# Latent attention's output computed transposed, its turn and product one slot later; rotated query turned during rv2

**Trace summary.** The page is one execution under the profiler, slowest core; times in us unless marked ns, Lnnn a source line. Parts: engine busy times, 40 slices in busy tenths (PEclk is TensorE's granted clock), DMA queues, the critical chain, the costliest instruction groups (busy, mean ns, idle before and its releaser), DMA issues.

```text
span 1170.8 us, 15935 instructions
## 1 busy us (share of the span) xinstructions
PE 1159.2 (99%) x5732; PEld 961.1 (82%) x5738; DVE 748.9 (64%) x1009; ACT 624.5 (53%) x969; POOL 64.2 (5%) x77
## 2 busy tenths in 40 slices
PE   8999999999999999999999999999999999999998
PEld 6787888888878888888898887788888888888887
DVE  5977656646585666655668778554745666556554
ACT  6687544445558655444456455466654455354444
POOL 3001000000000100000030042000000000000000
PEclk9999999999999999999999999999999999999999
DMA  8643555555555456555556555444665546555542
GB/s 291 187 138 125 167 192 186 191 184 193 152 157 162 160 182 195 182 193 183 180 182 210 167 163 168 121 122 127 171 192 180 183 145 204 191 186 190 187 156 106
DMA packets 95170, 203.44 MB, mean 174 GB/s; under 512 B 7885, under 2 KB 11109, under 8 KB 95120
## 3 DMA queue, kind: packets, MB, share of 16 engines
q1 hardware_dynamic: 93632, 199.61, 54.3%
q0 software_dynamic: 1184, 3.04, 0.9%
q10 hardware_dynamic: 304, 0.14, 0.0%
HBM read 201.70 MB, written 1.06 MB: 173 GB/s over the span
## 4 chain that ended last, share of the span: by engine, by line
PE 95%; DMA 2%; DVE 1%; ACT 1%; issue 0%; SPq 0%; POOL 0%; ACTq 0%
PE pair L717 17%; PE pair L719 17%; PE pair L718 17%; PE pair L827 8%; PE turn_ps L827 8%; PE pair L829 4%; PE turn_ps L829 4%; PE score L719 4%; PE score L718 4%; PE score L717 4%; PE turn_ps L745 3%; DMA raw<-in_w_in 1%; DMA raw<-in_attn_w_in 1%; PE score L1145 0%; PE score L1146 0%; DMA raw<-in_mlstm_w_in 0%
## 5 line engine op out<-in xcount | busy, mean ns | idle before, releaser
L1729 DVE TENSOR_TENSOR w_lo<-raw,w_hi 128x1024 fp32r<-128x1024 f32 (+2 forms) x380 | 455.7, 1224 | 189.7 <-ACT w_hi L1280 188.8
L1280 ACT ACTIVATE w_hi<-raw 128x1024 fp32r<-128x1024 f32 (+2 forms) x380 | 389.7, 1048 | 228.2 <-DMA raw<-in_mlp_w 65.3
L717 PE MATMUL pair<-w_hi,a_both 128*128 128x512 f32 (+3 forms) x544 | 218.6, 402 | 2.8 <-DVE a_both L1747 1.9
L719 PE MATMUL pair<-w_hi,a_both 128*128 128x512 f32 (+3 forms) x544 | 209.9, 386 | 0.0
L718 PE MATMUL pair<-w_lo,a_both 128*128 128x512 f32 (+3 forms) x544 | 209.2, 384 | 0.0
L827 PE MATMUL pair<-a_both,w_hi 128*128 128x512 f32 x384 | 143.5, 401 | 0.0
L827 PE MATMUL turn_ps<-a_both,w_hi 128*128 128x512 f32 x384 | 142.3, 398 | 0.0
L717 PEld LDWEIGHTS pair<-w_hi,a_both 128*128 128x128 f32 x544 | 102.3, 188 | 24.4 <-DVE a_both L1747 3.5
L719 PEld LDWEIGHTS pair<-w_hi,a_both 128*128 128x128 f32 x544 | 102.1, 188 | 20.9
L718 PEld LDWEIGHTS pair<-w_lo,a_both 128*128 128x128 f32 x544 | 102.5, 188 | 18.9 <-issue 1.2
L829 PE MATMUL pair<-a_both,w_lo 128*128 128x256 f32 x384 | 107.8, 281 | 0.0
(11 more groups left out here) (391 smaller groups left out, 1656.2 us busy)
## 6 DMA issues: line engine op xcount, KB each, us to landing
raw<-in_mlp_w SPq DMA_DIRECT2D x128, 512.0 KB, 3.5
raw<-in_w_in SPq DMA_DIRECT2D x64, 512.0 KB, 3.7
raw<-in_w_up SPq DMA_DIRECT2D x32, 512.0 KB, 3.6
raw<-in_w_down SPq DMA_DIRECT2D x32, 512.0 KB, 3.2
raw<-in_attn_w_in SPq DMA_DIRECT2D x24, 512.0 KB, 5.4
raw<-in_mlstm_w_in SPq DMA_DIRECT2D x24, 512.0 KB, 3.7
raw<-in_w_br SPq DMA_DIRECT2D x16, 512.0 KB, 4.5
raw<-in_attn_w_out SPq DMA_DIRECT2D x8, 512.0 KB, 3.7
```

Source lines behind the costliest of these rows:

```text
L717: pe.matmul(o, hi, whi, start=start, stop=False)
L719: return pe.matmul(o, lo, whi, start=False, stop=stop)
L1280: act.activation(w_hi[:, k % RING, 0:n], raw[:, k % RING, 0:n], ACT.Copy).then_inc(hi_ready, 1)
L1729: dve.tensor_tensor(w_lo[:, k % RING, 0:n], raw[:, k % RING, 0:n], w_hi[:, k % RING, 0:n], ALU.subtract).then_inc(lo_ready, 1)
```

**Timings so far.**

| | before |
|---|---|
| median of 3 runs | 1171.14 us (1170.56 to 1171.95) |
| profiled execution, its own time | 1172.54 us |
| span of its trace | 1170.8 us |
| PE busy | 1159.2 us (99%) |
| DVE busy | 748.9 us (64%) |
| ACT busy | 624.5 us (53%) |
| DMA | 203.44 MB, mean 174 GB/s |
| granted TensorE clock, mean of the run | 1.0 of full speed |
| chain that ended last | PE 95%, DMA 2%, DVE 1%, ACT 1% |

**Task.**

```python
cq = rms_norm(cq, q_lat_norm)
q = (cq @ w_uq).reshape(B, S, MLA_HEADS, MLA_QK_DIM)
ckv = rms_norm(ckv, kv_lat_norm)
kv = (ckv @ w_ukv).reshape(B, S, MLA_HEADS, MLA_NOPE_DIM + MLA_V_DIM)
...                                        # q, k normed, their last 64 values rotated
mo = causal_block_attention(q, k, v).reshape(B, S, MLA_V_W)
    # one block of 128 queries:
    #   s = (q @ k^T) * scale, masked with -1e30 above the diagonal
    #   pr = softmax(s, axis=-1);  mo = pr @ v
a_mla = mo @ w_bm
mixed = jax.nn.sigmoid(gr) * a_ret + jax.nn.sigmoid(gm) * a_mla
x = x + mixed @ w_o
```

**Modification.** Four things are done together.

- The product with the values takes the values as the stationary operand and the turned probabilities as the moving one, so its output has the value's features on the partitions and the tokens along the free axis (`lo_t`). One product is 256 columns wide and one 128, instead of three of 128. The four turns during br0 fall away; ScalarE and VectorE make the halves `a_hi` and `a_lo` straight from `lo_t`.
- The sum now belongs to the free axis of the output, so the probabilities are scaled ahead of their turn: VectorE multiplies `l_e` by the reciprocal, two instructions a head.
- The turn of the probabilities comes two slots behind the scores instead of one, and the product with the values three instead of two. `l_e` has three buffers instead of two.
- The turns of the rotated query (mqr0, mqr1) stand in slots 2 and 3 of rv2 instead of slot 0 of rv3, with VectorE's copies of them, and VectorE's `mla_k_rot` follows rv2.

```diff
@@ -238,15 +238,18 @@
...
     for name in ("mq", "mk"):
-        order.extend([(f"{name}n{b}", 1, 0) for b in range(4)])
-        order.extend([(f"{name}r{b}", 0, 1) for b in range(2)])
+        for b in range(4):
+            order.append((f"{name}n{b}", 1, 0))
+            if name == "mq" and b >= 2:
+                order.append((f"mqr{b - 2}", 0, 1))
+        if name == "mk":
+            order.extend([(f"mkr{b}", 0, 1) for b in range(2)])
     for h in range(MLA_H + 1):
         if h:
-            order.append((f"lv{h - 1}", 2, 0))
+            order.append((f"lv{h - 1}", 1, 0))
         if h < MLA_H:
...
     split("roT", pairs + pairs)
-    split("moT", pairs)
     split("pT", [2])
...
@@ -418,8 +421,8 @@
...
         flat_q = lq_sb[:, :, :, :].rearrange("p t h d -> p (t h d)")
-        lo_sb = flat_q[:, 0:TT * D].rearrange("p (t n) -> p t n", t=TT)
-        mix = lo_sb
+        lo_t = flat_q[:, 0:TT * D].rearrange("p (h s) -> p h s", s=S)
+        mix = flat_q[:, 0:TT * D].rearrange("p (t n) -> p t n", t=TT)
         KV = TT * MLA_H * (NOPE + P)
...
@@ -438,8 +441,8 @@
...
         gates = [gate_raw[:, n, :, :] for n in range(2)] + [work[:, n, :, :] for n in range(2)]
-        l_e = l_work[:, 0:2 * SCORE].rearrange("p (b n) -> p b n", b=2)
-        l_pt = l_work[:, 2 * SCORE:4 * SCORE].rearrange("p (b n) -> p b n", b=2)
+        l_e = l_work[:, 0:3 * SCORE].rearrange("p (b n) -> p b n", b=3)
+        l_pt = l_work[:, 3 * SCORE:5 * SCORE].rearrange("p (b n) -> p b n", b=2)
         with ExitStack() as ph:
...
@@ -607,7 +613,7 @@
...
                  "lat": (lat_hi, lat_lo, "q_lat_norm_2", 0), "roT": (b_hi, b_lo, "ret_norm_2", 0),
-                 "moT": (a_hi, a_lo, None, 0), "mixT": (b_hi, b_lo, None, 0), "pT": (p_hi, p_lo, None, 0)}
+                 "mixT": (b_hi, b_lo, None, 0), "pT": (p_hi, p_lo, None, 0)}
 
...
@@ -720,6 +726,9 @@
...
 
+                if source == "moT":
+                    pe.wait_ge(mo_lo, c // 2 + 1)
+                    return
                 name, j = turn_of(source, c)
...
@@ -1147,25 +1156,24 @@
...
             def mla_probs(h):
-                pe.wait_ge(l_exped, h + 1)
-                transposed(f"lp{h}", [l_e[:, h % 2, j * P:(j + 1) * P] for j in range(3)])
+                pe.wait_ge(l_scaled, h + 1)
+                transposed(f"lp{h}", [l_e[:, h % 3, j * P:(j + 1) * P] for j in (2, 0, 1)])
 
...
                 pe.wait_ge(turn_act, turn[f"lp{h}"]["act_end"])
-                v = [kv[:, tt, h, NOPE:] for tt in range(TT)]
-                pe.matmul(bank[:, 0:P], l_pt[:, h % 2, TALL], v[0], start=True, stop=True)
-                pe.matmul(bank[:, P:S], l_pt[:, h % 2, 0:P], v[0], start=True, stop=False)
-                pe.matmul(bank[:, P:S], l_pt[:, h % 2, P:S], v[1], start=False, stop=True).then_inc(turn_filled, 1)
+                pe.matmul(bank[:, 0:S], kv[:, 0, h, NOPE:], l_pt[:, h % 2, 0:S], start=True, stop=False)
+                pe.matmul(bank[:, P:S], kv[:, 1, h, NOPE:], l_pt[:, h % 2, S:SCORE], start=False, stop=True)\
+                    .then_inc(turn_filled, 1)
 
...
                     mla_score(n)
-                if n >= 2:
-                    mla_value(n - 2)
-                if 1 <= n <= MLA_H:
-                    mla_probs(n - 1)
+                if n >= 3:
+                    mla_value(n - 3)
+                if 2 <= n < MLA_H + 2:
+                    mla_probs(n - 2)
 
...
@@ -1187,11 +1195,10 @@
...
                 mla_turn("mq", "n", n)
+                if n >= 2:
+                    mla_turn("mq", "r", n - 2)
 
             def turns_k(n):
-                if n == 0:
-                    mla_turn("mq", "r", 0)
-                    mla_turn("mq", "r", 1)
                 mla_turn("mk", "n", n)
...
@@ -1201,7 +1208,7 @@
...
             dense("rg2", {n: (lambda n=n: mla_slot(4 + n)) for n in range(4)})
-            dense("rg3", {0: lambda: mla_slot(8), 1: lambda: mla_slot(9)})
+            dense("rg3", {n: (lambda n=n: mla_slot(8 + n)) for n in range(3)})
 
...
@@ -1211,10 +1218,7 @@
...
 
-            def mo_turn(c):
-                pe.wait_ge(turn_act, turn["lv7"]["act_end"])
-                transposed(f"moT.{c}", chunks_of(lo_sb, c, 2))
-            dense("br0", {2 * n + 1: (lambda n=n: mo_turn(2 * n)) for n in range(4)})
+            dense("br0")
             dense("br1")
...
@@ -1585,7 +1589,7 @@
...
                 for j, cols in enumerate((WIDE, TALL)):
-                    last = act.activation(l_e[:, b, cols], l_e[:, b, cols], ACT.Exp, bias=l_nm[:, b, j:j + 1],
+                    last = act.activation(l_e[:, h % 3, cols], l_e[:, h % 3, cols], ACT.Exp, bias=l_nm[:, b, j:j + 1],
                                           accum_out=l_sum[:, b, j:j + 1])
...
@@ -1596,18 +1600,15 @@
...
                 wait_turn(act, f"lv{h}")
-                act.wait_ge(l_reced, h + 1)
-                for tt in range(TT):
-                    act.activation(lo_sb[:, tt, h * P:(h + 1) * P], turn_bank(f"lv{h}")[:, tt * P:(tt + 1) * P],
-                                   ACT.Copy, scale=l_rec[:, h % 2, 1 - tt:2 - tt]).then_inc(turn_act, 1)
+                act.activation(lo_t[:, h, :], turn_bank(f"lv{h}")[:, 0:S], ACT.Copy).then_inc(turn_act, 1)
 
...
                     mla_exp(n - 1)
-                if n >= 2:
-                    mla_value(n - 2)
-                if 1 <= n <= MLA_H:
-                    mla_probs(n - 1)
+                if n >= 3:
+                    mla_value(n - 3)
+                if 2 <= n < MLA_H + 2:
+                    mla_probs(n - 2)
 
...
@@ -1667,7 +1668,7 @@
...
             empty_gate(2)
-            dense("rg3", {0: lambda: mla_slot(8), 1: lambda: mla_slot(9), 2: lambda: silu_gate(0),
+            dense("rg3", {0: lambda: mla_slot(8), 1: lambda: mla_slot(9), 2: lambda: (mla_slot(10), silu_gate(0)),
                           3: lambda: silu_gate(1)})
...
@@ -1679,7 +1680,14 @@
...
             empty("gr1", [gr[:, tt, HALF:D] for tt in range(TT)], ACT.Sigmoid, row_norm(5))
-            dense("br0", {2 * n + 1: (lambda n=n: split_turn(f"moT.{2 * n}")) for n in range(4)})
+            def split_mo(n):
+
+                wait_group(act, "gr1")
+                act.wait_ge(turn_act, turn["lv7"]["act_end"])
+                two = slice(2 * n, 2 * n + 2)
+                act.activation(a_hi[:, two, :], lo_t[:, two, :], ACT.Copy).then_inc(mo_hi, 1)
+
+            dense("br0", {2 * n + 1: (lambda n=n: split_mo(n)) for n in range(4)})
             dense("br1")
...
@@ -2283,19 +2291,22 @@
...
                 b = h % 2
-                if h >= 2:
-                    wait_turn(dve, f"lp{h - 2}")
-                dve.tensor_tensor(l_e[:, b, :], score[:, b, 0:SCORE], mask[:, :], ALU.add).then_inc(l_masked, 1)
+                if h >= 3:
+                    wait_turn(dve, f"lp{h - 3}")
+                dve.tensor_tensor(l_e[:, h % 3, :], score[:, b, 0:SCORE], mask[:, :], ALU.add).then_inc(l_masked, 1)
                 dve.wait_ge(l_masked, h + 1)
                 for j, cols in enumerate((WIDE, TALL)):
-                    last = dve.tensor_reduce(l_nm[:, b, j:j + 1], l_e[:, b, cols], AXIS, ALU.max, negate=True)
+                    last = dve.tensor_reduce(l_nm[:, b, j:j + 1], l_e[:, h % 3, cols], AXIS, ALU.max, negate=True)
                 last.then_inc(l_maxed, 1)
...
                 dve.wait_ge(l_exped, h + 1)
-                if h >= 2:
-                    dve.wait_ge(turn_act, turn[f"lv{h - 2}"]["act_end"])
-                dve.reciprocal(l_rec[:, h % 2, :], l_sum[:, h % 2, :]).then_inc(l_reced, 1)
+                b = h % 2
+                dve.reciprocal(l_rec[:, b, :], l_sum[:, b, :]).then_inc(l_reced, 1)
+                dve.wait_ge(l_reced, h + 1)
+                for j, cols in enumerate((WIDE, TALL)):
+                    last = dve.tensor_scalar(l_e[:, h % 3, cols], l_e[:, h % 3, cols], l_rec[:, b, j:j + 1], None, ALU.mult)
+                last.then_inc(l_scaled, 1)
 
...
@@ -2321,15 +2332,10 @@
...
             ret_value(0)
-            dense("rv2")
+            dense("rv2", {n: (lambda n=n: mla_rot_copy("mq", n - 2)) for n in (2, 3)})
+            mla_k_rot()
             ret_value(1)
-
-            def rv3_slot(n):
-                if n == 0:
-                    mla_rot_copy("mq", 0)
-                    mla_rot_copy("mq", 1)
-                    mla_k_rot()
-            dense("rv3", {n: (lambda n=n: rv3_slot(n)) for n in range(4)})
+            dense("rv3")
             ret_value(2)
...
@@ -2345,6 +2351,7 @@
...
                 wait_group(dve, f"br{n}")
+                dve.wait_ge(mo_lo, 4)
                 dve.wait_ge(group_act, groups["gr1"]["act_end"])
...
@@ -2363,7 +2370,13 @@
...
 
-            dense("br0", {2 * n + 1: (lambda n=n: split_turn(f"moT.{2 * n}")) for n in range(4)})
+            def split_mo(n):
+
+                dve.wait_ge(mo_hi, n + 1)
+                two = slice(2 * n, 2 * n + 2)
```

(6 more changed lines are left out.)

**Estimate beforehand.** The prediction took TensorE to bound the kernel where the change acts. Its terms, 1.8 + 1.0 + 0.3 = 3.1 us, took the time from 1171.1 to 1168.0 us, with a range of 1166.4 to 1170.4 us.

**Effect.** About level: a run takes 0.27% less time than it did.

| | before | after |
|---|---|---|
| median | 1170.81 us (22 runs) | 1167.22 us (22 runs, 1166.03 to 1170.87) |
| ratio, 95% interval | | 0.9973 (0.9967 to 0.9979) |
| profiled execution, its own time | 1172.54 us | 1169.77 us |
| span of its trace | 1170.8 us | 1168.0 us |
| PE busy | 1159.2 us | 1155.7 us |

The kernel is 0.27% faster, 3.2 us by the ratio and 3.6 us by the medians. All runs of both kernels together have medians of 1167.8 us (34) and 1170.9 us (47), 3.1 us apart.

A forecast was written before the change was run, and what follows sets the result against it.

The forecast's parts named there:

- TensorE bounds the stretch, so what leaves it comes off the end: Where the change acts, TensorE is busy 99% of the span; its time that goes away comes off nearly in full.
- The four turns during br0 cost 0.44 us each, 1.8 us: Between units of rv3 a turn of four transposes costs 0.44 us; removing br0's four turns saves 1.8 us.
- The wait of 1.0 us at the start of rv3 goes: Start of rv3: the key's first turn no longer waits for the bank held by the rotated query's copy; saves 1.0 us.
- The wait of 0.3 us for the exponentials goes: Attention slots: TensorE's one wait for the exponentials goes with the extra slot, saving 0.3 us.
- The product with the values hardly changes, 0.66 to 0.65 us a head: Value product: three narrow become one wide and one narrow, 0.66 to 0.65 us; under 0.1 us over eight heads.
- VectorE's scaling costs nothing, since TensorE reads it a slot later: Attention slots: VectorE scales 384 columns a head off the path, in a slot whose dense matmuls take 2.8 us.
- The way to a slower kernel: Eight heads' slots: late split weights, TensorE waits 0.5 us each, 4 us, near 1172 us; slower by over 0.2%: chance 0.06.

**Why the prediction was right.**

The main cause of the gain is time of TensorE's that fell away on a path where TensorE is busy 99% of the span: four turns of transposes behind the attention (1.73 us), a wait for the copy of the rotated query at the start of rv3 (1.26 us), and a wait for the exponentials (most of 0.59 us). Together the stretch from rv2 to bm0 is 3.58 us shorter in both traces of the changed kernel, 192.31 us against 195.89; the time fell by 3.6 us in the first measurement (1170.8 to 1167.2 us), by 2.7 us in the second (1170.9 to 1168.2) and by 3.1 us over all runs.

- *TensorE bounds the stretch, so what leaves it comes off the end.* Right. The stretch is 3.58 us shorter, and the medians of all runs differ by 3.1 us. With sixteen turns of unused data put in, the kernel took 1174.57 us, 6.3 us above the changed kernel beside it, for 7.11 us more in TensorE's timeline; the two agree within the scatter of the times, over 1 us each way.
- *The four turns during br0 cost 0.44 us each, 1.8 us.* Right. The stage that holds them got 1.73 us shorter, and the sixteen turns that no other engine dealt with cost 0.444 us each. So the gain needs nothing from ScalarE and VectorE, which make the halves of the same tile in both kernels, in 2.6 and 2.5 us of ScalarE and 3.0 and 2.7 us of VectorE.
- *The wait of 1.0 us at the start of rv3 goes.* Right in kind, a quarter too small in size. The stage got 1.26 us shorter, and 1.29 us longer again when the rotated query was turned in rv3 as before, for a recorded idle time of 1.02 us.
- *The wait of 0.3 us for the exponentials goes.* Right in kind, and in proportion the term that was most undersized: the slot that held the wait went from 1.55 to 0.98 us, 0.57 us for 0.33 us of recorded idle time. The missing part of both terms is the same, about 0.2 us: TensorE's matmuls overlap in a stream, and around a wait they don't. In the slot before, the last piece of the product would have let the next instruction start 0.23 us behind its own start, but it ran out its 0.39 us ahead of the idle time, and the first two spacings behind the wait were 0.06 us longer than after. The Trainium skill says as much of a stream (TensorE: Matmul & The Clock Gate, Step-by-step: what each phase is for): the drain of one matmul overlaps the filling of the next, and a matmul that stands alone cannot hide its drain. Here the trace agrees in direction, with 1.30 us of idle time that cost 1.51 us. That the extra slot is what removed this wait is read from the traces alone; no run took the slot away with the old scaling in place.
- *The product with the values hardly changes, 0.66 to 0.65 us a head.* Right: 0.68 us before and 0.65 us after (801.80 to 802.45). One wide and one narrow product stream as many columns as three narrow ones.
- *VectorE's scaling costs nothing, since TensorE reads it a slot later.* Right, and the second half of the sentence carries it. With the turn and the product a slot nearer again and the scaling kept, the kernel took 1181.55 us, 13.3 us above the changed one beside it: TensorE waited for the scaling in eight slots, 10.9 us in all, and for 3.4 us behind the first wait the granted clock was 0.50, which cost another 1.6 us. In the attention slots VectorE is busy 53% of the time before the change and 59% after. What made the scaling free is the slot, not the idle share.
- *The way to a slower kernel* (0.5 us of waiting in each head's slot) did not come: the trace after has no wait of TensorE from 720 to 880 us.

The sum of the terms was 3.1 us and the trace has 3.58; what two waits cost beyond their idle time is the difference, which the sum put at nothing. The forecast of 1168.0 us lies between the two measured medians, 1167.2 and 1168.2 us, and an agreement closer than that 1 us would be luck. What stays open is the scatter of the times, 1166.0 to 1173.0 us for one and the same program. The profiled execution after shows one source of it, a late transfer for the gate near the end that cost 2.76 us; four further profiles of this kernel and its variants did not have it. Why it landed late was not tried. A second lies ahead of the stretch, whose start moves from 717.6 to 718.9 us among these traces. A third may be the granted clock: the six of 34 executions of the changed kernel with a mean of 0.997 or 0.998 took 1169.9 to 1173.0 us, the others 1166.0 to 1169.9.

**What to carry to other kernels.**

On a path where TensorE is hardly ever idle, read the cost of a piece of work from the distance between starts with and without it, and count small turns too: 16 transposes of 128x128 were 1.7 us. Choosing the orientation of a product so that its output is already turned for the next one removes them, if the scaling that belonged to its rows can be moved to its input. When a step is added to a chain between engines, ask in which slot each link is ready: an engine that is idle 40% of the time can still hold up the other by 1.3 us in every slot, where its new work stands in order behind a wait for that same slot.

**What was not expected of the hardware.**

A wait of TensorE costs more than its recorded idle time: 0.33 us of idle time cost 0.54 us (0.57 with the cheaper product), 1.02 us cost 1.26 to 1.29 us, 1.30 us cost 1.51 us, and 1.95 us cost 2.17 us, so about 0.2 us each time. Behind that wait of 1.95 us, 1.4 us after TensorE had started again, the granted clock also fell to half for 3.4 us, and dense matmuls stood 0.43 us apart instead of 0.23, for another 1.6 us; behind the shorter waits of these traces it did not fall, nor behind the one of 2.76 us, so a wait's length alone does not tell it. And TensorE's timeline repeats far better than the time: each stage that two of the kernels share came out within 0.03 us in every one of their traces (94.89 us for the last stage four times), while medians of the same kernel from two measurements lay 1 us apart. Effects under 1 us are to be read from the stage, not from the time of the whole.
